# First v chunks in 384 and 128 columns, earlier weights, and GpSimd and VectorE work of block 0 in another order

## The chip, the cores and the metric

The kernel runs on all 8 cores of one Trainium2 chip, one sequence of the prompt and 16 rows of the sample per core, with no traffic between cores. The metric is the device time of the slowest core in microseconds. The runs shown have a median of 264.17 us (263.94 to 264.62).

## What is computed

One layer of a decoder trunk. Per token: RMS norm, one input projection of 1024 to 3072 columns (b, c, u, za, v, zb of 512 each), a gated short convolution on c*u, trailing means of v minus v with a small linear map, an output projection, the residual and a final RMS norm.

```python
proj = jnp.einsum('bsd,de->bse', h, w_in)
b_g, c_g, u, z_a, v, z_b = jnp.split(proj, ...)
cu = c_g * u;  yc = sum(conv_w[k] * up[:, k:k + s])          # 3 taps
y_a = b_g * yc * silu(z_a)
pooled = windowed mean of v (2, 4, 8, 16) - v                # one window per group of 128 channels
y_b = einsum(pooled, pool_w) * pool_scale * silu(z_b)
y = einsum(concat(y_a, y_b), w_out);  out = rmsnorm(x + y) * final_g
```

## The kernel before, in words

A core holds 2048 prompt tokens in 16 row blocks of 128 (x0 to x15), worked in four blocks of 512 tokens, and 64 sample tokens (row block 16, called S), worked inside block 0. The five engines run in parallel, each through its own list of instructions in order; they meet only at semaphores. All order is written out by hand.

**Start.** SyncE asks for the gain row, then x0 to x3, xs, consts and the sample's pool state (L1084 to L1088). GpSimd computes each row block's root (`rstd`, L949) and asks for the weights between the roots (`w_piece`, L939); its DMAs cast f32 to bf16. ScalarE squares each row block (`square`, L566), VectorE scales it (`first_normalise`, L738) into `xsb`, TensorE transposes it (L386) into two PSUM banks, and ScalarE and VectorE copy one bank each into `hT` (L592, L744). Between transposes TensorE runs dummy matmuls (`keep_busy`, L375). It also spreads the gain row over the partitions (L368).

**Block 0 on TensorE** (L494 to L533). All four v chunks (group 3, 2, 1, 0; a chunk is 8 matmuls of 512 columns at L424 into one of four banks `pP`), with the sample's transposes (L397) inside them; the sample's v chunks; the zb chunks; then for j = 0 to 3: u, `pool_map(0, 3 - j)` (L434, which waits for `pool_diff(0, 3 - j)` through `d_pl`), c, za, b, each of the four chunks followed by its sample chunk of 64 columns. A chunk waits until the chunk four places earlier has left its bank: b of j for c of j, for example. Then the output projection (L477) of row blocks 0 to 3 and S, with the transposes of x4 to x7 inside it.

**Block 0 on the others.** ScalarE copies v, u and zb, za through silu, and computes the first tap (L653). GpSimd makes the trailing sums (`window_sums`, L989) of the four groups, then of the sample; the buffers `s2buf` to `s16buf` are single, so a sum waits for the `pool_diff` that reads its buffer. It asks for `w_out` between them. VectorE does `pool_diff` (L751, L760, L763, L767) of the four groups ahead of the j loop, and in the loop `pool_out` (L773), `times_c` (L783), `conv` (L794 to L808); after j = 2 also the sample's four `pool_diff`. Then it normalises x4 and x5 (L728).

Blocks 1 to 3 repeat the pattern without a sample; the change doesn't touch them.

Of the kernel before, what the change touches and what calls it, by code (L numbers as in the profile page):

```python
# [13 lines left out]
NKC = 8  # L14
# [78 lines left out]
def build_program():  # L93
# [24 lines left out]
    with contextlib.ExitStack() as es:  # L118
# [117 lines left out]
        for b in range(4):  # L236
            CHUNKS += [(x, "v", g) for x in GROUP[b] for g in GS_DOWN]
            CHUNKS += [(x, "zb", g) for g in GS_DOWN for x in GROUP[b]]
            for j in range(4):
                CHUNKS += [(x, kind, j) for kind in ("u", "c", "za", "b") for x in GROUP[b]]  # L240
# [26 lines left out]
        a_ev = Count(sem("a_ev"), SUBS[:9])  # L267
# [7 lines left out]
        d_ev = Count(sem("d_ev"), range(4))  # L275
# [19 lines left out]
        m_x = [sem(f"m_x{i}") for i in range(NXS)]  # L295
        m_xs = sem("m_xs")
# [23 lines left out]
        def x_landed(gs):  # L320
            return (m_xs, 16) if gs == 16 else (m_x[gs % NXS], 16 * (gs // NXS + 1))
# [40 lines left out]
        def _(t):  # L362
# [27 lines left out]
            def transposes(gs, q):  # L390
                m = rows(gs)
                pe.wait_ge(d_xs.sem, d_xs.n(gs))
                if gs == 16:
                    pe.wait_ge(d_ev.sem, d_ev.n(2))
# [4 lines left out]
                ins.then_inc(pe_tr.up(gs), 1)  # L399

            def project(b, kind, i):
                c = (b, kind, i)
                place = PLACE[c]
                n = ntok(b)
                bank = pP[place % 4]
                if place >= 4:
                    was = CHUNKS[place - 4]
                    pe.wait_ge(evac(was).sem, evac(was).n(was))
                elif place < 2:
                    pe.wait_ge(d_g.sem, d_g.n(place))  # L410
                if kind == "v" and i < 2 and b in (1, 2, 3):
                    pe.wait_ge(d_th.sem, d_th.n(last_in_bank(b - 1, 1 - i)))
                piece, off, width = W_TABLE[COLS[kind] + 128 * i]
                pe.wait_ge(m_w[piece], 16)
                if kind == "v":
                    for gs in ([16] if b == S else range(4 * b, 4 * b + 4)):
                        if 8 <= gs < 16:
                            pe.wait_ge(*flipped(gs))
                            continue
                        pe.wait_ge(a_ev.sem, a_ev.n(gs))  # L420
                        if gs < 4:
                            pe.wait_ge(d_ev.sem, d_ev.n(gs))
# [22 lines left out]
            def out_matmul(b, gs, h, i):  # L445
# [12 lines left out]
                if i == 0:  # L458
                    pe.wait_ge(m_wo[side], 16)
                    before = bank_before(gs, h)  # L460
                    if before:
                        pe.wait_ge(d_th.sem, d_th.n(before))
                    else:
                        pe.wait_ge(d_ev.sem, d_ev.n(3))
# [85 lines left out]
        def _(t):  # L550
# [43 lines left out]

            def evacuate(gs):
# [65 lines left out]
            first_evacuate(0)  # L661
            square("x", 3)
            first_evacuate(1)
            first_evacuate(2)
            first_evacuate(3)
            square("x", 16)
            for g in GS_DOWN:
                take_v(0, g)
                if g == 1:
                    evacuate(16)  # L670
            for g in GS_DOWN:
                take_v(S, g)
            for g in GS_DOWN:
                take_zb(0, g)
                take_zb(S, g)
            for j in range(4):
# [3 lines left out]
                first_tap(S, j)  # L680
                take_za(0, j)
                take_za(S, j)
                if j == 2:
                    square("x", 4)
                    square("x", 5)
# [32 lines left out]
        def _(t):  # L718
# [149 lines left out]
            for gs in range(3):  # L868
                first_normalise(gs + 1)
                first_evacuate(gs)  # L870
# [4 lines left out]
            for g in GS_DOWN:  # L875
# [58 lines left out]
        def _(t):  # L934
# [9 lines left out]

            def rstd(kind, gs):
# [57 lines left out]
            w_piece(1)  # L1003
            rstd("x", 2)
            w_piece(2)
            w_piece(3)
            rstd("x", 3)
            w_piece(4)
            w_piece(5)
            w_piece(6)  # L1010
            t.dma_start(out=pw[:].rearrange("p g d -> p (g d)"), in_=pw_d).then_inc(m_pw, 16)
            rstd("x", 16)
# [3 lines left out]
            for g in GS_DOWN:  # L1016
                window_sums(0, g)
            w_out_half(0)
            w_out_half(1)
            for g in GS_DOWN:  # L1020
# [21 lines left out]
        def _(t):  # L1042
            sp = Engine(t)

            def load_x(gs):
                if gs == 16:
                    t.dma_start(out=xt_s[0:64, :], in_=xs_d[:, :]).then_inc(m_xs, 16)
                    return
# [36 lines left out]
            for gs in (0, 1, 2, 3, 16):  # L1085
                load_x(gs)
            t.dma_start(out=consts[:], in_=const_d).then_inc(m_const, 16)
            t.dma_start(out=v_ext_s[:, :, 0:240], in_=sp_d).then_inc(m_sp, 16)  # L1088
            sp.wait_ge(m_w[6], 16)
            load_x(4)  # L1090
            load_x(5)
            sp.wait_ge(m_w[7], 16)
            load_x(6)
            load_x(7)
            t.dma_start(out=fgb[:], in_=fg_d).then_inc(m_fg, 16)
# [98 lines left out]
```

## Time and profile before

| | |
|---|---|
| median of the runs | 264.17 us |
| profiled execution | 264.83 us |
| its span, slowest core (5) | 263.3 us |
| spans of the other cores | 260.4 to 263.0 us |
| TensorE busy | 250.6 us (95% of the span) |
| VectorE, ScalarE, GpSimd busy | 165.3, 97.2, 86.1 us |

A span runs from a core's first to its last instruction. In the timelines a row gives the start, the duration, the engine, the line, the operation with its tiles, and how many instructions are merged; in brackets stands the engine's idle time before the row and what ended it. A matmul's duration is a latency of a pipeline: the distance between starts tells the pace. The granted clock is the share of TensorE's full clock of 2.4 GHz that it was given; its other level is 1.2 GHz, 0.50.

### The profile page before, as it was taken

Reading aid. Unit: us, or ns where it says so; the run is one execution under the profiler, and the core shown is the slowest. Engines: PE = TensorE matmul, PEld = TensorE weight load, DVE = VectorE, ACT = ScalarE, POOL = GpSimd, SP = SyncE. Lnnn points to the kernel's source line nnn. Section 1 sums busy time; section 2 is a strip of 40 time slices with the busy share of each in tenths; the row PEclk is TensorE's granted clock in tenths of the full one; section 3 lists DMA queues with packets and bytes.
Section 4 is the critical chain, followed back from the end, with each engine's and each line's share of the span. In section 5 each row is a group of like instructions: output and inputs, shape, how many; then the busy total and the mean of one; then the engine's idle time right before and its main releaser. Section 6 shows DMA issues by size and latency. Waiting matters only on the chain.

```text
span 263.3 us, 4361 instructions; the slowest of 8 cores (260.4 to 263.3 us)
## 1 busy us (share of the span) xinstructions
PE 250.6 (95%) x1356; PEld 117.6 (45%) x1356; DVE 165.3 (63%) x276; ACT 97.2 (37%) x182; POOL 86.1 (33%) x108
## 2 busy tenths in 40 slices
PE   6969999999999999999989999999999999999990
PEld 2334555555455444444434444444444444444450
DVE  1652475667795754878867537888657326655484
ACT  4264332325445654343113452442134332222142
POOL 1377887002000598301001687000012981000011
PEclk9979999999999999999999999999999999999999
DMA  6999999999930697111102960111103300000025
GB/s 174 235 163 162 169 167 200 202 199 208 197 117 3 224 333 206 40 42 41 40 2 120 283 238 1 40 42 40 42 40 141 143 2 0 0 2 2 0 100 218
DMA packets 18584, 30.14 MB, mean 114 GB/s; under 512 B 11073, under 2 KB 12353, under 8 KB 17794
## 3 DMA queue, kind: packets, MB, share of 16 engines
q1 hardware_dynamic: 16546, 21.09, 25.8%
q0 software_dynamic: 1872, 8.52, 20.1%
q8 instruction: 11, 0.18, 0.3%
q10 hardware_dynamic: 144, 0.26, 0.3%
q14 instruction: 11, 0.09, 0.1%
HBM read 27.05 MB, written 9.24 MB: 138 GB/s over the span
## 4 chain that ended last, share of the span: by engine, by line
PE 83%; DVE 6%; DMA 4%; issue 3%; ACT 1%; SPq 0%; POOL 0%; POOLq 0%; DVEq 0%; ACTq 0%
PE pP L424 61%; PE pP L477 9%; PE pO L477 8%; DMA xt<-xp 4%; DVE xsb L728 1%; PE pW L434 1%; DVE sa L801 1%; PE pT L397 1%; PE pO L472 1%; PE pP L375 1%; DVE A L794 1%; ACT A L653 1%; DVE mix L773 1%; DVE cu_ext L783 0%; DVE xt L851 0%
## 5 line engine op out<-in xcount | busy, mean ns | idle before, releaser
L424 PE MATMUL pP<-hT,w_in_bf 128*128 128x512 bf16 x768 | 171.8, 379 | 0.8 <-DVE hT L744 0.7
L424 PEld LDWEIGHTS pP<-hT,w_in_bf 128*128 128x128 bf16 x768 | 73.9, 98 | 87.1 <-issue 1.4
L566 ACT ACTIVATE junk<-xt 128x1025 bf16<-128x1025 f32 (+1 forms) x32 | 33.9, 1058 | 42.9 <-DVE xt L821 35.0
L949 POOL TENSOR_TENSOR rh<-ssh,neghalf 128x1 f32<-128x1 f32 x16 | 8.8, 548 | 101.3 <-ACT junk L566 100.3
L477 PE MATMUL pO<-w_out_bf,mix 128*128 128x512 bf16 (+1 forms) x136 | 30.3, 373 | 1.1 <-DVE mix L805 1.1
L653 ACT ACTIVATE A<-cu_ext,consts_sb 128x512 f32<-128x512 f32 x16 | 11.5, 722 | 52.4 <-DVE cu_ext L783 50.0
L949 POOL TENSOR_TENSOR rx<-ssx,neghalf 128x1 f32<-128x1 f32 (+1 forms) x17 | 10.5, 620 | 62.3 <-ACT junk L566 62.2
L477 PE MATMUL pP<-w_out_bf,mix 128*128 128x512 bf16 (+1 forms) x128 | 28.4, 372 | 0.0
L989 POOL TENSOR_TENSOR s2buf<-v_ext 128x526 f32<-128x526 f32 (+3 forms) x16 | 23.0, 1435 | 1.8
L851 DVE SCALAR_TENSOR_TENSOR xt<-xt,rh,fgb 128x1024 f32<-128x1024 f32 x15 | 20.7, 1379 | 3.6 <-POOL rh L949 3.6
L794 DVE SCALAR_TENSOR_TENSOR A<-cu_ext,consts_sb,A 128x512 f32<-128x512 f32 x16 | 12.0, 752 | 14.9 <-ACT A L653 14.9
L477 PEld LDWEIGHTS pO<-w_out_bf,mix 128*128 128x128 bf16 x136 | 13.0, 98 | 16.2 <-issue 2.0
L477 PEld LDWEIGHTS pP<-w_out_bf,mix 128*128 128x128 bf16 x128 | 12.4, 98 | 13.8
L629 ACT ACTIVATE cu_ext<-pP 128x512 f32<-128x512 f32 x16 | 9.5, 595 | 22.8 <-PE pP L424 22.8
L728 DVE SCALAR_TENSOR_TENSOR xsb<-xt,rx,gb 128x1024 bf16<-128x1024 f32 (+1 forms) x13 | 16.5, 1278 | 1.6 <-POOL rx L949 1.6
L989 POOL TENSOR_TENSOR s4buf<-s2buf 128x524 f32<-128x524 f32 (+5 forms) x15 | 16.0, 1065 | 2.1
L821 DVE TENSOR_TENSOR xt<-pO,xt 128x512 f32<-128x512 f32 (+1 forms) x17 | 11.1, 670 | 7.6 <-PE pO L477 7.6
L821 DVE TENSOR_TENSOR xt<-pP,xt 128x512 f32<-128x512 f32 (+1 forms) x16 | 10.7, 671 | 8.0 <-PE pP L477 8.0
L620 ACT ACTIVATE sbz<-pP 128x512 f32<-128x512 f32 x16 | 9.6, 597 | 14.7 <-PE pP L424 14.3
L613 ACT ACTIVATE v_ext<-pP 128x512 f32<-128x512 f32 x16 | 9.5, 595 | 14.3 <-PE pP L424 14.3
L783 DVE TENSOR_TENSOR cu_ext<-pP,cu_ext 128x512 f32<-128x512 f32 x16 | 11.0, 684 | 5.8 <-PE pP L424 5.7
L797 DVE SCALAR_TENSOR_TENSOR A<-cu_ext,consts_sb,A 128x512 f32<-128x512 f32 x16 | 12.0, 751 | 2.0 <-DVE A L794 0.5
(98 smaller groups left out, 197.6 us busy)
## 6 DMA issues: line engine op xcount, KB each, us to landing
xt<-xp SPq DMA_DIRECT2D x16, 512.0 KB, 5.7
yp<-xt SPq DMA_DIRECT2D x15, 512.0 KB, 2.8
w_in_bf<-w_in POOLq DMA_DIRECT2D x4, 1024.0 KB, 26.5
w_out_bf<-w_out POOLq DMA_DIRECT2D x2, 1024.0 KB, 35.2
w_in_bf<-w_in POOLq DMA_DIRECT2D x4, 256.0 KB, 8.7
w_in_bf<-w_in POOLq DMA_DIRECT2D x2, 512.0 KB, 11.4
fgb<-fg SPq DMA_DIRECT2D x1, 512.0 KB, 31.2
v_ext_s<-sp SPq DMA_DIRECT2D x1, 480.0 KB, 15.1
```

The lines of the kernel that those rows point to most:

```text
L424: ins = t.matmul(bank[:, 0:n], lhsT=w_in[:, off + kc * width:off + kc * width + 128], rhs=hT_of(b)[:, kc, 0:n], start=(kc == 0), stop=(kc ...
L477: ins = t.matmul(out_bank(gs, h)[0:m, 0:n], lhsT=mix_of(b)[:, kc, c0:c0 + m], rhs=w_out[:, side, kc, lo:lo + n], start=(i == 0), stop=(i = ...
L566: t.activation(out=junk[0:m, 0:D + 1], in_=with_eps(gs), func=AF.Square, scale=1.0 / ROOT_D, accum_out=dst[0:m, gs:gs + 1]).then_inc(a_sq. ...
L653: t.activation(out=A_of(b, j), in_=cu(b, j, 0, ntok(b)), func=AF.Copy, scale=cw[:, 3 * j:3 * j + 1]).then_inc(a_t1.up((b, j)), 1)
L728: t.scalar_tensor_tensor(out=xsb[q][0:m, :], in0=xtile(gs)[0:m, :], scalar=rx[0:m, gs:gs + 1], in1=gb[0:m, :], op0=ALU.mult, op1=ALU.mult) ...
L783: t.tensor_tensor(out=cu_new(b, j), in0=bank_of(c), in1=cu_new(b, j), op=ALU.mult).then_inc(d_ch.up(c), 1)
L794: t.scalar_tensor_tensor(out=A, in0=cu(b, j, u, u + n), scalar=cw[:, 3 * j + 1:3 * j + 2], in1=A, op0=ALU.mult, op1=ALU.add).then_inc(d_ow ...
L797: t.scalar_tensor_tensor(out=A, in0=cu(b, j, 2 * u, 2 * u + n), scalar=cw[:, 3 * j + 2:3 * j + 3], in1=A, op0=ALU.mult, op1=ALU.add).then_ ...
L821: t.tensor_tensor(out=x, in0=out_bank(gs, h)[0:m, 0:cs.stop - cs.start], in1=x, op=ALU.add).then_inc(d_th.up((gs, h)), 1)
L851: t.scalar_tensor_tensor(out=xtile(gs)[0:m, :], in0=xtile(gs)[0:m, :], scalar=rh[0:m, gs:gs + 1], in1=fgb[0:m, :], op0=ALU.mult, op1=ALU.m ...
L949: t.tensor_tensor(out=dst[0:m, gs:gs + 1], in0=src[0:m, gs:gs + 1], in1=neghalf[0:m, :], op=ALU.pow).then_inc(done.up(gs), 1)
L989: ins = t.tensor_tensor(out=wsb[ww][:, lo:hi], in0=in0, in1=in1, op=ALU.add)
```

## The change

TensorE: the first projections are cut. v3 and v2 are computed for columns 0 to 383 (row blocks 0 to 2) ahead of row block 3's transposes, v1 behind them, then columns 384 to 511 of the three, then v0 whole. The sample's transposes move behind zb1, and its v and zb chunks behind zb0. ScalarE copies both halves of row block 2, ahead of x3's square; x5's square moves between the taps and za of j = 3, xs's square behind the v copies. GpSimd asks for weights 0 and 1 as soon as the gain row is in, weights come in 14 pieces instead of 10, and xs, the pool state, x4 to x7 and the final gain are asked for by GpSimd instead of SyncE. The sums of (0,3) stand ahead of the sample's root. VectorE does only `pool_diff(0, 3)` ahead of the sample's normalise, and the other three inside the j loop; `pool_out` stands behind the two `times_c`.

```diff
-W_PIECES = [[(COL_V + 128 * g, 128)] for g in GS_DOWN] + [[(COL_ZB + 256, 256)], [(COL_ZB, 256)]] + [
+W_PIECES = [[(COL_V + 128 * g, 128)] for g in GS_DOWN] + [[(COL_ZB + 128 * g, 128)] for g in GS_DOWN] + [
+    [(a + 128 * j, 128), (b + 128 * j, 128)] for j in range(2) for a, b in ((COL_U, COL_C), (COL_ZA, COL_B))] + [
     [(COL_U + 128 * j, 128), (COL_C + 128 * j, 128), (COL_ZA + 128 * j, 128), (COL_B + 128 * j, 128)]
-    for j in range(4)]
+    for j in range(2, 4)]
...
+            def project_first(i, lo, hi):
...
+                for gs in range(lo // 128, hi // 128):
+                    evacuated(gs)
...
+                    ins = t.matmul(bank[:, lo:hi], lhsT=w_in[:, off + kc * width:off + kc * width + 128],
+                                   rhs=hT[0][:, kc, lo:hi], start=(kc == 0), stop=(kc == NKC - 1))
...
             keep_busy(4)
+            project_first(3, 0, 384)
+            project_first(2, 0, 384)
             first_transposes(3)
-            for g in GS_DOWN:
-                project(0, "v", g)
-                if g == 1:
-                    transposes(16, 0)
+            project_first(1, 0, 384)
+            for g in (3, 2, 1):
+                project_first(g, 384, 512)
+            project_first(0, 0, 512)
+            for g in (3, 2, 1):
+                project(0, "zb", g)
+            transposes(16, 0)
+            project(0, "zb", 0)
             for g in GS_DOWN:
                 project(S, "v", g)
-            for g in GS_DOWN:
-                project(0, "zb", g)
                 project(S, "zb", g)
...
             first_evacuate(0)
+            first_evacuate(1)
+            first_evacuate_2()
             square("x", 3)
-            first_evacuate(1)
-            first_evacuate(2)
             first_evacuate(3)
-            square("x", 16)
             for g in GS_DOWN:
                 take_v(0, g)
...
+                if j == 3:
+                    square("x", 5)
                 take_za(0, j)
                 take_za(S, j)
...
             first_evacuate(3)
-            normalise(16, 0)
...
-            for g in GS_DOWN:
-                pool_diff(0, g)
+            pool_diff(0, 3)
+            normalise(16, 0)
             for j in range(4):
-                pool_out(0, 3 - j, pW[:, :], (0, 3 - j))
                 times_c(0, j)
                 times_c(S, j)
+                pool_out(0, 3 - j, pW[:, :], (0, 3 - j))
                 conv(0, j)
                 conv(S, j)
+                if j < 3:
+                    pool_diff(0, 2 - j)
                 if j == 2:
                     for g in GS_DOWN:
                         pool_diff(S, g)
...
             pool.wait_ge(p_id.sem, p_id.n("half"))
+            pool.wait_ge(m_g, 16)
+            w_piece(0)
+            w_piece(1)
             rstd("x", 0)
-            w_piece(0)
+            w_piece(2)
...
+            window_sums(0, 3)
+            rstd("x", 16)
+            window_sums(0, 2)
+            window_sums(0, 1)
+            w_piece(12)
+            window_sums(0, 0)
+            w_piece(13)
+            load_x(4)
+            load_x(5)
+            load_x(6)
             w_out_half(0)
+            load_x(7)
             w_out_half(1)
+            t.dma_start(out=fgb[:], in_=fg_d).then_inc(m_fg, 16)
             for g in GS_DOWN:
                 window_sums(S, g)
```

## Rows read from the trace of the kernel before

**Rows 1.** List of cores: span and mean granted TensorE clock.
```profile
core 5: 263.3 us, clock 0.992
```

**Rows 2.** The page's part 4: shares of the last chain by engine.
```profile
PE 83%; DVE 6%; DMA 4%; issue 3%; ACT 1%; SPq 0%; POOL 0%; POOLq 0%; DVEq 0%; ACTq 0%
```

**Rows 3.** That chain in order of time: start us, us, what.
```profile
2.34 10.32 DMA xt<-xp
```

**Rows 4.** Timeline of TensorE on core 5 at the start.
```profile
4.23 3.78 PE L368 MATMUL pP<-hT,ones_row 1*128 1x512 f32 x4
...
15.66 0.38 PE L386 MATMUL pT<-ident_bf,xsb 128*128 128x128 bf16 x4 [1.61 <-DVE xsb L738]
16.32 0.47 PE L386 MATMUL pO<-ident_bf,xsb 128*128 128x128 bf16 x4 [0.28 <-DVE xsb L738]
...
20.03 5.34 PE L424 MATMUL pP<-hT,w_in_bf 128*128 128x512 bf16 x24 [0.68 <-DVE hT L744]
```

**Rows 5.** Timeline of TensorE on core 0, ahead of j = 0.
```profile
35.39 1.89 PE L424 MATMUL pP<-hT,w_in_bf 128*128 128x512 bf16 x8 [1.46 <-DMA w_in_bf<-w_in]
```

**Rows 6.** Timeline of ScalarE at the start.
```profile
12.79 1.06 ACT L566 ACTIVATE junk<-xt 128x1025 bf16<-128x1025 f32 x1 [4.47 <-DMA xt<-xp]
...
16.14 0.60 ACT L592 ACTIVATE hT<-pT 128x512 bf16<-128x512 bf16 x1 [0.18 <-PE pT L386]
```

**Rows 7.** Timeline of TensorE, first round of the j loop.
```profile
38.69 0.38 PE L434 MATMUL pW<-pooled,pw_bf 128*128 128x512 bf16 x1
...
42.82 1.89 PE L424 MATMUL pP<-hT,w_in_bf 128*128 128x512 bf16 x8
44.55 0.40 PE L424 MATMUL pP<-hT_s,w_in_bf 128*128 128x64 bf16 x8
...
46.74 0.38 PE L434 MATMUL pW<-pooled,pw_bf 128*128 128x512 bf16 x1
```

**Rows 8.** Timeline of GpSimd, 6 to 46 us.
```profile
6.76 0.73 POOL L939 DMA_DIRECT2D w_in_bf<-w_in  x1
...
22.96 1.10 POOL L989 TENSOR_TENSOR s2buf<-v_ext 128x526 f32<-128x526 f32 x1
...
38.50 0.80 POOL L989 TENSOR_TENSOR s2buf<-v_ext_s 128x288 f32<-128x288 f32 x1 [0.88 <-DVE pooled L763]
...
42.77 0.80 POOL L989 TENSOR_TENSOR s8buf<-s4buf 128x64 f32<-128x64 f32 x1
...
45.10 0.32 POOL L989 TENSOR_TENSOR s2buf<-v_ext_s 128x64 f32<-128x64 f32 x1
```

**Rows 9.** DMA queues: packets from 2 to 12 us, then 12 to 14.
```profile
q1 hardware_dynamic: 839, 2.36, 96.5%
...
q0 software_dynamic: 101, 0.20, 55.8%
```

**Rows 10.** The page's part 2: GB/s in 40 slices of 6.6 us.
```profile
GB/s 174 235 163 162 169 167 200 202 199 208 197 117 3 224 333 206 40 42 41 40 2 120 283 238 1 40 42 40 42 40 141 143 2 0 0 2 2 0 100 218
```

**Rows 11.** Timeline of VectorE, 28 to 48 us.
```profile
28.78 0.83 DVE L760 TENSOR_TENSOR tmpfix<-s16buf,invcnt 128x15 f32<-128x15 f32 x1
...
37.06 0.69 DVE L751 SCALAR_TENSOR_TENSOR pooled<-s2buf,v_ext 128x512 bf16<-128x512 f32 x1
37.86 0.16 DVE L760 TENSOR_TENSOR tmpfix<-s2buf,invcnt 128x1 f32<-128x1 f32 x1
38.12 0.16 DVE L763 TENSOR_TENSOR pooled<-tmpfix,v_ext 128x1 bf16<-128x1 f32 x1
...
47.41 0.74 DVE L773 SCALAR_TENSOR_TENSOR mix<-pW,consts_sb,sbz 128x512 bf16<-128x512 f32 x1
```

**Rows 12.** Timeline of TensorE at the end of block 0.
```profile
73.00 0.61 PE L397 MATMUL pT<-ident_bf,xsb 128*128 128x128 bf16 x8 [0.32 <-DVE xsb L728]
```

**Rows 13.** Stretch 16.5 to 19.9, cores 5 and 1: PEclk is third from last.
```profile
16.50:19.90 3.40, 2.85 (x16) 1.49 (x13) 2.19 (x5) 1.12 (x3) 2.23 (x5) 0.50 1.01 142
...
16.50:19.90 3.40, 2.41 (x17) 1.07 (x16) 2.07 (x4) 1.63 (x3) 2.27 (x5) 1.00 0.98 125
```

More of the change, by code:

```diff
@@ L236, in build_program @@
         for b in range(4):
-            CHUNKS += [(x, "v", g) for x in GROUP[b] for g in GS_DOWN]
-            CHUNKS += [(x, "zb", g) for g in GS_DOWN for x in GROUP[b]]
+            CHUNKS += [(b, "v", g) for g in GS_DOWN]
+            for g in GS_DOWN:
+                CHUNKS += [(b, "zb", g)]
+            if b == 0:
+                CHUNKS += [(S, kind, g) for g in GS_DOWN for kind in ("v", "zb")]
             for j in range(4):
@@ L295, in build_program @@
         m_x = [sem(f"m_x{i}") for i in range(NXS)]
+        m_xq = [sem(f"m_xq{i}") for i in range(4, 8)]
         m_xs = sem("m_xs")
@@ L320, in x_landed @@
         def x_landed(gs):
-            return (m_xs, 16) if gs == 16 else (m_x[gs % NXS], 16 * (gs // NXS + 1))
+            if gs == 16:
+                return m_xs, 16
+            if gs in range(4, 8):
+                return m_xq[gs - 4], 16
+            return m_x[gs % NXS], 32 if gs in range(8, 12) else 16
         def out_bank(gs, h):
@@ L399, in transposes, with evacuated @@
                 ins.then_inc(pe_tr.up(gs), 1)
+            def evacuated(gs):
+                pe.wait_ge(a_ev.sem, a_ev.n(gs))
+                if gs in (0, 1, 3):
+                    pe.wait_ge(d_ev.sem, d_ev.n(gs))
+            def project_first(i, lo, hi):
+                c = (0, "v", i)
+                bank = pP[PLACE[c]]
+                if PLACE[c] < 2:
+                    pe.wait_ge(d_g.sem, d_g.n(PLACE[c]))
+                for gs in range(lo // 128, hi // 128):
+                    evacuated(gs)
+                piece, off, width = W_TABLE[COLS["v"] + 128 * i]
+                pe.wait_ge(m_w[piece], 16)
+                for kc in range(NKC):
+                    ins = t.matmul(bank[:, lo:hi], lhsT=w_in[:, off + kc * width:off + kc * width + 128],
+                                   rhs=hT[0][:, kc, lo:hi], start=(kc == 0), stop=(kc == NKC - 1))
+                if hi == 512:
+                    ins.then_inc(pe_ch.up(c), 1)
             def project(b, kind, i):
@@ L593, in first_evacuate, with first_evacuate_2 @@
                              func=AF.Copy).then_inc(a_ev.up(gs), 1)
+            def first_evacuate_2():
+                for h in range(2):
+                    act.wait_ge(pe_tr.sem, pe_tr.n((2, h)))
+                    t.activation(out=hT[0][:, 4 * h:4 * h + 4, 256:384], in_=first_bank(2, h),
+                                 func=AF.Copy).then_inc(a_ev.up((2, 0) if h == 0 else 2), 1)
             def evacuate(gs):
@@ L661, in _ @@
             first_evacuate(0)
+            first_evacuate(1)
+            first_evacuate_2()
             square("x", 3)
-            first_evacuate(1)
-            first_evacuate(2)
             first_evacuate(3)
-            square("x", 16)
             for g in GS_DOWN:
                 take_v(0, g)
-                if g == 1:
-                    evacuate(16)
+            square("x", 16)
+            for g in (3, 2, 1):
+                take_zb(0, g)
+            evacuate(16)
+            take_zb(0, 0)
             for g in GS_DOWN:
                 take_v(S, g)
-            for g in GS_DOWN:
-                take_zb(0, g)
                 take_zb(S, g)
@@ L943, in w_out_half, with load_x @@
                             in_=wout_d[:, h * NKC * 512:(h + 1) * NKC * 512]).then_inc(m_wo[h], 16)
+            def load_x(gs):
+                t.dma_start(out=xt[gs][:, :], in_=xp[gs * 128:(gs + 1) * 128, :]).then_inc(m_xq[gs - 4], 16)
             def rstd(kind, gs):
@@ L1015, in _ @@
             w_piece(9)
-            for g in GS_DOWN:
-                window_sums(0, g)
+            t.dma_start(out=pw[:].rearrange("p g d -> p (g d)"), in_=pw_d).then_inc(m_pw, 16)
+            t.dma_start(out=v_ext_s[:, :, 0:240], in_=sp_d).then_inc(m_sp, 16)
+            w_piece(10)
+            w_piece(11)
+            window_sums(0, 3)
[8 more added lines that the diff above has]
+            load_x(6)
             w_out_half(0)
+            load_x(7)
             w_out_half(1)
+            t.dma_start(out=fgb[:], in_=fg_d).then_inc(m_fg, 16)
             for g in GS_DOWN:
@@ L1084, in _ @@
             t.dma_start(out=gain_row, in_=ng_d).then_inc(m_g, 16)
-            for gs in (0, 1, 2, 3, 16):
+            for gs in range(4):
                 load_x(gs)
             t.dma_start(out=consts[:], in_=const_d).then_inc(m_const, 16)
[L1088 to L1095, printed above, removed]
+            sp.wait_ge(m_w[len(W_PIECES) - 1], 16)
             load_sample_halves()
```

37 lines of the change are left out of this document (13 added, 24 removed).

## The prediction

> **What bounds the kernel now.** I read the list of cores first [rows 1]: core 5 is the longest with 263.3 us. The profiled execution took 264.83 us, so 1.5 us lie around core 5's span; the runs shown have a median of 264.17, 0.66 below it. The sums below are shifts against core 5, and I add them to 264.17. The chain that ended last is TensorE for 83% of the span [rows 2]. From 20 us on, TensorE is full on every core, so only two things count: when the projections begin, and every microsecond that TensorE waits afterwards. The chain in order of time says what opens it: x block 2, asked for at 2.34, lands 10.32 us later [rows 3]. In the timeline of the start [rows 4] TensorE stands idle 1.61 us for block 2, transposes it until 16.8, fills time with dummy matmuls (L375), transposes block 3, and projects from 20.03. On core 5 the weights were never late, but core 0 waited 1.46 us for the piece of j = 0 [rows 5]. That is the kind of wait that the change aims at.
>
> **Start.** ScalarE's square of block 2 began at 12.79 and its second half was through the transposes at 16.32 + 0.47 = 16.8: 4.0 us from square to transposed [rows 4, 6]. In the new order ScalarE copies both halves of block 2 (0.60 us each [rows 6]), and the first projection can start near 17.5. Only then is block 3 squared. The same 4.0 us bring its transposes to an end at 21.5; TensorE meanwhile has two chunks of 384 columns to do. A chunk of 512 takes 44.55 - 42.82 = 1.73 us [rows 7], so 384 columns take 1.30 and 128 take 0.43. The split adds 24 weight loads; eight matmuls of 64 columns with their loads fit into 0.40 us [rows 7], 0.05 each, as long as a 128-column matmul, so I cost them at nothing. Behind 21.5 there remain 384 + 3 x 128 + 512 columns: 1.3 + 1.3 + 1.73 = 4.3, ending at 25.8. Before it was 20.03 + 4 x 1.73 = 26.95. With block 2 landing as before the gain is 1.1 us.
>
> It will not land as before. Pieces 0 and 1 are now asked for as soon as the gain row is in, where the first went out at 6.76 [rows 8]. TensorE spreads that row at 4.23 [rows 4], behind dummies; I take 3 us as the time of the request. Until 12 us the software queue (GpSimd's) moved nothing, and SyncE's took the whole of the DMA; from 12 to 14 the software queue's packets took 56% of it [rows 9]. The first request came at 6.76, so it took some 5 us to become traffic. Asked for at 3, weights flow from about 8 and take half of each engine while blocks 2 and 3 are under way. The price is bounded by 0 and by the two pieces' own time: 2 x 256 KB at the 165 GB/s of the stretch in which weights flow alone [rows 10] is 3.1 us. I take 1.5 us, since not all of it meets block 2. The Trainium skill (DMA: Bandwidth & Descriptors, Latency and other measured facts) puts the first byte of a GpSimd request at about 1 us; by that the weights would meet blocks 0 and 1 as well and the price is nearer to 3. The row speaks for 5 us. Net start: -1.1 + 1.5 = **+0.4** (-1.1 to +2.0).
>
> **The sample's transposes.** The sample's normalise now stands behind pool_diff(0,3) on VectorE, and its root behind the sums of (0,3) on GpSimd. Counted from the end of block 3's transposes, chunk v3 is complete at 1.3 + 0.43 = 1.7, copied by 2.7, and GpSimd's four sums end 4.9 us later, at 7.6 (they began at 22.96 and let pool_diff start 0.8 ahead of its second step at 28.78 [rows 8, 11]). pool_diff starts 0.1 later; its steps take 0.8 + 0.3 + 0.3 with GpSimd quiet, while the 15-column product alone took 0.83 with GpSimd busy, against 0.16 [rows 11]. GpSimd goes on to (0,2) here, so I take the busy value for it and for the halo copy: the normalise starts near 10.6, lasts 1.3, and the transposes can start at 12.0. TensorE arrives at 4.3 + 3 x 1.73 = 9.5. **+2.5** (1.2 to 3.0).
>
> **pool_diff moved into the j loop.** This is the term that decides. The product for group 2 - j is issued behind both convs of j, but TensorE's pool_map at j + 1 still stands right behind the u chunks, and it waits for that result. Before, all four were done by 38.3 [rows 11], ahead of the first pool_map at 38.69 [rows 7]. Now: VectorE leaves the sample's conv at 47.41 [rows 11]; it cannot leave earlier, since conv needs TensorE's b chunk (42.82 to 44.55). Then pool_diff: 37.06 to 37.86 for the first step, to 38.12 for the second, 0.16 for the third and 0.1 to TensorE: 1.3 us. pool_map(0,2) would start at 48.75, against 46.74. The loop's period is 10.05 instead of 8.05 us: TensorE idles 2.0 us, its c, za and b chunks queued behind, for each of three rounds. **+6.0**; with GpSimd busy each round would cost 2.7 (8.0). The old pool_out in that place used 0.7 us of VectorE's slack and moves into its wait for the first tap, so it costs nothing.
>
> **The sample's sums.** window_sums(S,3) overwrites the buffer s2buf that (0,0) left, so GpSimd waits for pool_diff(0,0): the row at 38.50 follows VectorE's product at 38.12 directly [rows 8, 11]. That product now comes at the end of j = 2. Behind it VectorE has the four sample pool_diffs in its queue, which wait for GpSimd's ten sums: 38.50 to 45.42, 6.9 us. Some of them ran beside VectorE's work (0.80 for 64 columns at 42.77, 0.32 at 45.10 [rows 8]); with VectorE waiting I estimate 6.1 for the ten, taking two such excesses off. Counted from pool_map(0,0), times_c(0,3) starts at 0.1 + 6.1 + 0.3 = 6.5, and TensorE's b chunk, which needs the bank of c, at 7.3 (0.7 for 512 columns, as in the row at 37.06, and 0.1) instead of 42.82 - 38.69 = 4.1. **+3.1** (4.0 with the 6.9).
>
> **The end of block 0.** The first tap now follows that late c, and the square of x5 (1.1 us [rows 6]) stands between the taps and take_za. VectorE comes to normalise(4) about 0.8 us later against TensorE than before, where TensorE waited 0.32 for it [rows 12]. **+0.8** (0.4 to 1.3). The reordered weights and x4 to x7 come in one queue; the weight pieces gain time by what is moved behind them, and TensorE is 10 us later anyway, so no wait is left there and none is saved on core 5.
>
> **The clock.** Behind the idle 1.61 us core 5's granted clock stood at 0.50 from 16.5 to 19.9, half of 2.4 GHz, while core 1 kept 1.00 in that stretch [rows 13]. 3.4 us at half the clock cost 1.7 us. The changed kernel has five waits of 2.0 us or more. I take two falls: **+3.4** (0 to 8.5).
>
> **Sum**: 0.4 + 2.5 + 6.0 + 3.1 + 0.8 + 3.4 = 16.2; 264.17 + 16.2 = 280.4 us. Blocks 1 to 3 are only moved.
>
> **Rivals.** (a) The clock doesn't fall, the weights disturb block 2 by 0.8 less and the sample's transposes wait 0.4 less: 16.2 - 3.4 - 0.8 - 0.4 = 11.6, 275.8 us. For it: the idle times are broken up by work and core 1 kept its clock. (b) The clock falls nearly each time and block 2 is late by the full 3 us: 16.2 + 3.4 + 1.5 = 21.1, 285.3 us; all eight cores count through the slowest. (c) Other side, faster: VectorE's wait for GpSimd and TensorE's wait for pool_diff are covered, and early chunks and early weights keep their gain, -1.3: 262.9 us. It decides from the point where pool_diff reaches TensorE by 46.74; the row at 47.41 says VectorE isn't even free then. (d) The early start does nothing and stalls cancel: no change, for the same reason improbable.
>
> **How the numbers follow.** Forecast 0.50, (a) 0.28, (b) 0.18, (c) 0.03, (d) 0.01. The range reaches from just under (a) to just over (b): 274 to 286. A measurement of this kernel can tell about 0.3% from no change. Slower 0.96, same 0.01, faster 0.03.
>
> **What would show it.** In the changed trace: pool_map with an idle time of about 2.0 us behind VectorE's pooled, three times; one idle of 3 us ahead of the b chunk of j = 3, released by VectorE's cu_ext, with GpSimd's s2buf of the sample starting only at the end of j = 2; about 2.5 us ahead of the sample's transposes. The first projection starts near 19 at 384 columns, and software-queue traffic begins near 8. The prediction is wrong if pool_map doesn't wait, or if the sample's sums still start ahead of the j loop; the size hangs most on the granted clock behind the waits.

## The result and the profile after

The changed kernel takes 277.55 us in the median (276.88 to 278.16), against 264.34 us for the kernel before on the same chip: a ratio of 1.050 (1.0472 to 1.0529), 13.2 us slower. The forecast was 280.4 (274 to 286), counted from a median of 264.17, which with a fourth run is 264.34. The profiled execution took 278.16 us; core 0 is now the longest, where core 5 was [rows 1].

List of cores, kernel after:

```profile
core 0: 276.4 us, clock 0.979
core 1: 274.8 us, clock 0.985
core 2: 272.2 us, clock 0.993
core 3: 273.6 us, clock 0.991
core 4: 275.6 us, clock 0.981
```

Cores 5 to 7 lie at 274.4 to 275.1 with 0.985. The spans go roughly with the granted clock: that is the first thing to see here. The shares of the last chain (the page's part 4), against [rows 2]:

```profile
PE 73%; DVE 9%; issue 5%; POOL 4%; DMA 3%; ACT 2%; SPq 0%; POOLq 0%; DVEq 0%; ACTq 0%
```

TensorE fell from 83 to 73%, and GpSimd, which had 0% of the chain, has 4%. Where they entered is told by TensorE's waits on core 0 (total us, times, longest):

```profile
PE pW L459 <- DVE pooled L801: 6.0, 3, 2.0
PE pP L449 <- DVE cu_ext_s L821: 3.3, 1, 3.3
PE pT L404 <- DVE xsb L766: 2.3, 1, 2.3
```

The timeline of TensorE on core 0 puts them in place; it answers to [rows 4, 7, 12]:

```profile
16.16 2.76 PE L425 MATMUL pP<-hT,w_in_bf 128*128 128x384 bf16 x16
...
23.91 5.34 PE L449 MATMUL pP<-hT,w_in_bf 128*128 128x512 bf16 x24
31.51 0.39 PE L404 MATMUL pT<-ident_bf,xsb 64*128 64x64 bf16 x8 [2.25 <-DVE xsb L766]
...
39.24 0.38 PE L459 MATMUL pW<-pooled,pw_bf 128*128 128x512 bf16 x1
...
49.44 0.58 PE L459 MATMUL pW<-pooled,pw_bf 128*128 128x512 bf16 x1 [1.99 <-DVE pooled L801]
49.82 3.41 PE L449 MATMUL pP<-hT,w_in_bf 128*128 128x512 bf16 x8
...
61.33 0.38 PE L459 MATMUL pW<-pooled,pw_bf 128*128 128x512 bf16 x1 [1.98 <-DVE pooled L801]
...
71.56 0.38 PE L459 MATMUL pW<-pooled,pw_bf 128*128 128x512 bf16 x1 [1.98 <-DVE pooled L801]
...
79.19 1.77 PE L449 MATMUL pP<-hT,w_in_bf 128*128 128x512 bf16 x6 [3.33 <-DVE cu_ext_s L821]
...
82.05 4.38 PE L503 MATMUL pO<-w_out_bf,mix 128*128 128x512 bf16 x16
...
86.38 0.61 PE L404 MATMUL pT<-ident_bf,xsb 128*128 128x128 bf16 x8
```

A round without a half clock lasts 71.56 - 61.33 = 10.2 us where it lasted 8.05 [rows 7]: the 1.98 in brackets and 0.2 on top. Most of the 0.2 is the way of counting: the bracket begins where the row before ends, 0.40 after its start, while without a wait the next row starts 0.23 after it (46.51 and 46.74 on core 5 before). The projections start at 16.16, where core 5 before had 20.03 [rows 4] and core 0 before 17.35, and all four v chunks are done at 23.91, where zb begins. The row at 49.82 takes 3.41 us for eight matmuls that else take 1.89: half clock. The last row has no wait at all, where 0.32 stood before [rows 12].

What VectorE did ahead of the second pool_map (its timeline), the counterpart of [rows 11]:

```profile
47.96 0.68 DVE L789 SCALAR_TENSOR_TENSOR pooled<-s8buf,v_ext 128x512 bf16<-128x512 f32 x1
48.75 0.17 DVE L798 TENSOR_TENSOR tmpfix<-s8buf,invcnt 128x7 f32<-128x7 f32 x1
49.02 0.17 DVE L801 TENSOR_TENSOR pooled<-tmpfix,v_ext 128x7 bf16<-128x7 f32 x1
```

TensorE had ended its u chunk at 47.46 (47.06 + 0.40), and VectorE only began the product at 47.96. Its last row released pool_map. Then the sums of the sample; timeline of GpSimd, against [rows 8]:

```profile
71.52 0.79 POOL L1033 TENSOR_TENSOR s2buf<-v_ext_s 128x288 f32<-128x288 f32 x1 [31.07 <-DVE pooled L801]
...
77.33 0.36 POOL L1033 TENSOR_TENSOR s2buf<-v_ext_s 128x64 f32<-128x64 f32 x1
```

GpSimd stood 31 us with nothing but this wait ahead of it, from 40.4 on, since the buffer s2buf was free only behind pool_diff(0,0). Its ten sums then take 6.2 us, and VectorE's times_c of j = 3 stands behind them.

The clock is seen in two windows of the same stretch, core 0 and then core 2 (the granted clock is third from last):

```profile
49.50:52.90 3.40, 3.40 (x9) 1.23 (x10) 0.00 (x0) 0.00 (x0) 0.00 (x0) 0.50 0.98 173
...
49.50:52.90 3.40, 3.40 (x31) 1.84 (x30) 2.82 (x5) 1.67 (x4) 0.00 (x0) 1.00 0.98 205
```

Core 2, with the same waits, kept 2.4 GHz, and core 0 had 1.2 GHz. Core 0 was at half clock in three such stretches (32.4, 49.5 and 80.2 us), core 4 in two; cores 1, 5, 6 and 7 had one of 6.8 us near 75, which began inside the wait of 3.3 us; core 3 had one, core 2 none. The spans are in that order. The stretches differ in what they cost, since a slow TensorE waits less elsewhere: from the end of the v chunks to block 1, core 0 lost 3.5 us against core 2 by its three, and not three times 1.7 (it starts block 1 at 100.48 and core 2 at 96.25, and 0.7 of that was there at the end of the v chunks).

### The profile page after: what moved, and what is told of

The parts are those of the page before. It is cut to its first block, busy times and chain, and to the rows that moved or that the text cites. A ratio compares the mean times of both kernels' runs of the same rounds, so it can differ in the third digit from the quotient of the medians.

```text
span 276.4 us, 4391 instructions; the slowest of 8 cores (272.2 to 276.4 us)
## 1 busy us (share of the span) xinstructions
PE 253.0 (92%) x1356; PEld 119.6 (43%) x1380; DVE 163.1 (59%) x275; ACT 98.0 (35%) x183; POOL 90.8 (33%) x119
## 4 chain that ended last, share of the span: by engine, by line
PE 73%; DVE 9%; issue 5%; POOL 4%; DMA 3%; ACT 2%; SPq 0%; POOLq 0%; DVEq 0%; ACTq 0%
PE pP L449 52%; PE pO L503 9%; PE pP L503 9%; DMA xt<-xp 3%; DVE xsb L766 2%; PE pW L459 1%; POOL s2buf L1033 1%; DVE pooled L789 1%; POOL s4buf L1033 1%; DVE A L832 1%; ACT A L690 1%; DVE xsb L776 1%; PE pT L404 1%; DVE sa L839 1%; POOL s8buf L1033 1%
## 5 line engine op out<-in xcount | busy, mean ns | idle before, releaser
L449 PE MATMUL pP<-hT,w_in_bf 128*128 128x512 bf16 x718 | 166.4, 384 | 4.5 <-DVE cu_ext_s L821 3.3
L449 PEld LDWEIGHTS pP<-hT,w_in_bf 128*128 128x128 bf16 x736 | 71.7, 99 | 88.6 <-issue 7.2
L1033 POOL TENSOR_TENSOR s2buf<-v_ext 128x526 f32<-128x526 f32 (+3 forms) x16 | 21.6, 1348 | 1.8 <-ACT v_ext L650 0.2
L503 PEld LDWEIGHTS pO<-w_out_bf,mix 128*128 128x128 bf16 x136 | 13.2, 99 | 16.6 <-issue 2.7
L503 PEld LDWEIGHTS pP<-w_out_bf,mix 128*128 128x128 bf16 x128 | 12.3, 97 | 13.8
L666 ACT ACTIVATE cu_ext<-pP 128x512 f32<-128x512 f32 x16 | 9.5, 595 | 23.9 <-PE pP L449 23.9
L766 DVE SCALAR_TENSOR_TENSOR xsb<-xt,rx,gb 128x1024 bf16<-128x1024 f32 (+1 forms) x13 | 16.5, 1278 | 0.0
```

Source lines behind the costliest of these rows:

```text
L503: ins = t.matmul(out_bank(gs, h)[0:m, 0:n], lhsT=mix_of(b)[:, kc, c0:c0 + m], rhs=w_out[:, side, kc, lo:lo + n], start=(i == 0), stop=(i = ...
L766: t.scalar_tensor_tensor(out=xsb[q][0:m, :], in0=xtile(gs)[0:m, :], scalar=rx[0:m, gs:gs + 1], in1=gb[0:m, :], op0=ALU.mult, op1=ALU.mult) ...
L1033: ins = t.tensor_tensor(out=wsb[ww][:, lo:hi], in0=in0, in1=in1, op=ALU.add)
```

## The experiments

Ratios are against the kernel before in the same series, with 95% intervals, and can differ by some tenths of a per cent from the quotient of two medians; what a difference in spans is worth in a ratio is 0.38% per us.

**Theory.** Four things make the loss: each pool_diff moved into the j loop costs TensorE 2.0 us (6.0); the sample's sums behind pool_diff(0,0) cost 3.3; the sample's transposes cost 2.25; and idle times bring falls of the clock. **Rivals.** The loss comes mostly from the start (weights against x), or the falls come from something other than the idles.

**e1: VectorE's three pool_diff back ahead of the loop.** Everything else of the change stays.

```diff
             normalise(16, 0)
+            for g in (2, 1, 0):
+                pool_diff(0, g)
             for j in range(4):
...
-                if j < 3:
-                    pool_diff(0, 2 - j)
```

> The changed kernel with pool_diff of groups 2, 1 and 0 ahead of the j loop again, behind the sample's normalise; all else stays. Theory (VectorE's order is the cost): the three waits of 2.0 us ahead of pool_map and the one of 3.3 us ahead of the b chunk of j = 3 go, the sample's sums run beside the loop again, and with the waits go most of the falls of the clock, 3.5 us or so: 277.5 - 9.3 - 3.5 = 264.7 us. The wait of 2.2 us at the sample's transposes stays. Rival (the start and the reordered DMA requests are the cost): it stays above 270 us, with waits for w_in.

Measured: 265.69 us, ratio 1.0042 (1.0016 to 1.0068). Of TensorE's waits in block 0 of core 7, the longest core, one of over 1.0 us is left:

```profile
PE pT L404 <- DVE xsb L766: 2.6, 2, 2.3
```

These few lines make 12 of the 13 us (1.050 - 1.0042 of 264.75): the loop's waits, the sums' wait and most half clocks go with them. The rival that blames the start falls here, as the start is that of the changed kernel. What stays is the 2.25 at the sample's transposes, and behind it a fall on some cores. Windows of cores 7 and 4:

```profile
30.00:38.00 8.00, 5.56 (x75) 3.35 (x76) 6.29 (x11) 2.49 (x9) 7.56 (x8) 0.79 1.06 200
...
30.00:38.00 8.00, 5.75 (x87) 3.87 (x89) 6.29 (x11) 2.80 (x11) 7.56 (x8) 1.00 1.06 198
```

Cores 5, 6 and 7 have such a fall, with spans of 263.7, 262.4 and 264.4 us; the other five lie at 262.5 to 262.8, so on core 6 it cost nothing that shows.

**e2: only the sample's four pool_diff out of the way**, behind the loop; the three of block 0 stay in it.

```diff
-                if j == 2:
-                    for g in GS_DOWN:
-                        pool_diff(S, g)
+            for g in GS_DOWN:
+                pool_diff(S, g)
```

> The changed kernel with the sample's four pool_diff behind the j loop instead of behind j = 2; the other three stay in the loop. Theory: VectorE's times_c(0,3) is no longer queued behind GpSimd's ten sums, so the 3.3 us ahead of the b chunk of j = 3 go and the three waits of 2.0 us stay; with one fall of the clock less 277.5 - 3.3 - 1.7 = 272.5 us (274.2 if no fall goes with it). Rival: the sums, which still start late, now hold up the sample's pool map or normalise(4), and the time stays within 1 us of 277.5.

Measured: 274.06 us, 1.0354 (1.0332 to 1.0376). The wait of 3.3 is gone, and the others stand as they were; waits of core 6, the longest:

```profile
PE pW L459 <- DVE pooled L801: 5.9, 3, 2.0
PE pT L404 <- DVE xsb L766: 3.1, 2, 2.3
```

The median falls by 3.5 us against the changed kernel (1.46% by the ratios, 3.9 us), so the wait of the sums was wholly on the path, and the three of 2.0 are independent of it. Cores 3 and 6, with two stretches at half clock, have 271.2 and 272.5 us, the other six 269.1 to 270.4. I had expected 272.5 if a fall went with the wait; it didn't on the slowest core.

**e3: the kernel before with VectorE's loop part alone.** Start, requests and TensorE's order are those of before.

```diff
-            for g in GS_DOWN:
-                pool_diff(0, g)
+            pool_diff(0, 3)
...
-                pool_out(0, 3 - j, pW[:, :], (0, 3 - j))
                 times_c(0, j)
                 times_c(S, j)
+                pool_out(0, 3 - j, pW[:, :], (0, 3 - j))
                 conv(0, j)
                 conv(S, j)
+                if j < 3:
+                    pool_diff(0, 2 - j)
```

> The kernel before with nothing but VectorE's part of the loop changed: pool_diff(0, 2 - j) behind the convs of j, pool_out behind the two times_c. Start, weights and requests are those of before. Theory: all of the loss that the waits explain comes with this alone: 264.3 + 3 x 2.0 + 3.3 = 273.6 us, and with one or two falls of the clock 275.3 to 277. Rival (most of the loss comes from the start and the DMA): under 270 us.

Measured: 275.95 us, 1.0447 (1.0382 to 1.0511). Waits of core 0:

```profile
PE pW L434 <- DVE pooled L763: 5.9, 3, 2.0
PE pP L424 <- DVE cu_ext_s L783: 3.3, 1, 3.3
PE pP L424 <- DMA w_in_bf<-w_in: 1.7, 1, 1.7
```

The same two waits come without the new start: the three of 2.0 on each core, the other at 3.3 on six cores and 3.5 on two. The rest of the change together adds 0.5% to this at the medians, within the intervals.

**e4: the waits filled.** The changed kernel with extra dummy matmuls (work that nothing reads) on TensorE ahead of the sample's transposes, of three pool_map and of b of j = 3. If the half clock comes from the idles, it goes, and the waits themselves stay as time.

```diff
+            def fill(n):
+                for _ in range(n):
+                    t.matmul(pT[:, :].bitcast(F32), lhsT=w_in[:, 0:128], rhs=hT[0][:, 0, :], start=True, stop=True)
...
+            fill(9)
             transposes(16, 0)
...
+                if j > 0:
+                    fill(8)
...
+                    if (kind, j) == ("b", 3):
+                        fill(14)
```

> The changed kernel with dummy matmuls of 512 columns where TensorE waits: 9 ahead of the sample's transposes, 8 ahead of each of the last three pool_map, 14 ahead of the b chunk of j = 3. They fill 1.7 to 3.0 us of each wait, and the waited-for work comes no sooner. Theory (the granted clock falls behind these waits and costs the slowest core 3.4 to 5.1 us): the clock stays at 1.00 on all cores through the loop and the time is 277.5 - 4 = 273.5 us. Rival (a fall costs nothing, because TensorE waits again anyway): within 0.8 us of 277.5, or longer.

Measured: 274.95 us, 1.0386 (1.0364 to 1.0408), with the spans of all cores at 271.8 to 273.1. Timeline of core 0:

```profile
44.99 1.89 PE L389 MATMUL pT<-hT,w_in_bf 128*128 128x512 bf16 x8
...
47.15 0.38 PE L464 MATMUL pW<-pooled,pw_bf 128*128 128x512 bf16 x1 [0.27 <-DVE pooled L811]
```

Windows of core 1, which is the longest, in the loop:

```profile
40.00:60.00 20.00, 19.48 (x146) 9.69 (x145) 12.78 (x32) 4.77 (x12) 0.87 (x2) 1.00 1.02 211
```

against core 0 of the changed kernel:

```profile
40.00:60.00 20.00, 17.25 (x126) 8.50 (x125) 11.74 (x29) 4.77 (x12) 0.45 (x1) 0.91 1.02 210
```

The matmuls fill the time in which pool_map waited, and no core's clock falls in block 0's loop. Nothing else was changed, and the kernel gains 1.1% (2.6 us by the medians, 3.0 by the ratios). So the half clock does come from the idles, and it made about 3 of the 13 us on the slowest core; the other 10 are the waits less the gain of the start.

Which idles it comes behind can be counted in the profiled executions of the changed kernel, e1, e2 and e3 (eight cores each). Behind the wait of 3.3 us (3.5 on two cores of e3) it fell on 10 of 16 cores, behind the 2.2 to 2.3 at the sample's transposes on 8 of 24, and behind the 2.0 at pool_map in 6 of 72 cases, all at the first of the three waits.

**e6: e1, and the sample's normalise ahead of pool_diff(0,3)** on VectorE, as it was before.

```diff
-            pool_diff(0, 3)
             normalise(16, 0)
-            for g in (2, 1, 0):
+            for g in GS_DOWN:
                 pool_diff(0, g)
```

> The kernel of e1_diffs_ahead with one step moved: the sample's normalise ahead of pool_diff(0,3) on VectorE, the other three behind it, all ahead of the j loop. Theory: the sample's transposes wait for VectorE's queue (0.8 + 0.9 + 0.3 + 0.8 us of pool_diff(0,3) with GpSimd busy). The wait of 2.2 us goes, TensorE being there at about 29 us with the operand ready at about 29, and with it the one fall of the clock that three cores showed: 265.7 - 2.2 - 1.2 = 262.3 us, faster than the kernel before by some 0.9%. Then the start and the weights are shown to be worth about 2 us. Rival (GpSimd's root of the sample, behind the sums of (0,3), is what ends last): a wait of over 1 us stays and the time is 264 us or more.

Measured: 265.98 against 265.3 us in this series, ratio 0.9987 (0.9957 to 1.0018). The medians lean one way and the ratio the other, so no difference from the kernel before can be told, where 262.3 us was expected. The wait at the sample's transposes shrank from 2.25 to 0.7. On core 4 the normalise began only at 27.08, released by the root that stands behind the sums, and took 1.99 us beside GpSimd's sums, where it had taken 1.27. But a new one stands later, on each core (0.3 to 2.3 us); timeline of core 4:

```profile
68.52 3.61 PE L503 MATMUL pO<-w_out_bf,mix 128*128 128x512 bf16 x16 [2.33 <-DMA w_out_bf<-w_out]
```

In the changed kernel w_out had landed by the time, as TensorE came to these matmuls only at 82.05. The requests of x4 to x6 stand ahead of it in GpSimd's queue since the change.

**e7: e6 with the start in its old order** (whole chunks of 512 columns behind all four row blocks), and the new requests.

```diff
-            project_first(3, 0, 384)
-            project_first(2, 0, 384)
             first_transposes(3)
-            project_first(1, 0, 384)
-            for g in (3, 2, 1):
-                project_first(g, 384, 512)
-            project_first(0, 0, 512)
+            for g in GS_DOWN:
+                project_first(g, 0, 512)
```

(ScalarE's and VectorE's copies go back with it.)

> The kernel of e6_sample_normalise_first with the start of TensorE, ScalarE and VectorE as before: whole v chunks behind block 3's transposes, block 3's square ahead of the copies, block 2's second half copied by VectorE. The requests stay those of the change. Theory (the split is what gains): with blocks 2 and 3 landing near 11 and 14 us the v chunks end at 14 + 5.1 + 6.9 = 26 us against 11 + 12.7 = 23.8 with the split, so it is 1.5 to 2.2 us longer than e6. Rival (the reordered requests alone gain, since the wait for the piece of j = 0 is gone): within 0.5 us of e6.

Measured: 1.0051 (1.0023 to 1.0079), so the split is worth 0.6% by the ratios (1.7 us; the medians are 1.1 us apart) where weights are asked for early. Its core 1 shows what the split hides:

```profile
18.88 0.48 PE L395 MATMUL pW<-ident_bf,xsb 128*128 128x128 bf16 x4 [2.71 <-DVE xsb L772]
...
20.91 3.57 PE L425 MATMUL pP<-hT,w_in_bf 128*128 128x512 bf16 x8 [0.78 <-DVE hT L778]
```

2.71 us for row block 3, and eight matmuls then at 1.2 GHz. Part of the price is the clock: the three cores with such a stretch (0, 1 and 7) have spans of 264.7 to 266.0 us, the other five 261.1 to 262.8.

**e8: e6 with weights 0 to 3 asked for behind the roots**, as they were before.

```diff
-            pool.wait_ge(m_g, 16)
-            w_piece(0)
-            w_piece(1)
             rstd("x", 0)
-            w_piece(2)
+            w_piece(0)
             rstd("x", 1)
-            w_piece(3)
-            w_piece(4)
+            w_piece(1)
             rstd("x", 2)
+            w_piece(2)
+            w_piece(3)
+            w_piece(4)
```

> The kernel of e6_sample_normalise_first with weight pieces 0, 1, 2 and 3 asked for behind the roots again (0 behind block 0's, 1 behind block 1's, 2 to 4 behind block 2's), the split start kept. Theory of the prediction (early weights take their share from blocks 2 and 3): block 2 lands up to 1.5 us and block 3 about 2 us earlier; but piece 1 lands near 18 instead of 16 us and the second chunk waits for it, so the time is between 0.5 us below and 1.5 us above e6. Rival (early weights delay nothing): blocks 2 and 3 land at the same times and it is 1 to 2 us longer than e6, all of it a wait for w_in.

Measured: 1.0048 (1.002 to 1.0076), so beside the split the early requests are worth 0.6% by the ratios (1.6 us; 0.7 by the medians). The DMA's issues of core 0, row block 3 (KB, us to landing), in e6:

```profile
xt<-xp SPq DMA_DIRECT2D x1, 512.0 KB, 11.8
```

and in e8:

```profile
xt<-xp SPq DMA_DIRECT2D x1, 512.0 KB, 8.4
```

Over the eight cores, block 2 landed at 10.9 us in the mean in e6 and 10.5 in e8, block 3 at 14.3 and 12.3. So early weights delay block 3 by 2.0 us in the mean (core 0, shown above, is one of the cores with the most), and the split hides it. The 0.4 for block 2 is too small to be told from nothing in one execution each, with 3 us between the cores. Without early weights two cores wait over 1 us for weights, core 1 of e8:

```profile
21.63 6.17 PE L425 MATMUL pP<-hT,w_in_bf 128*128 128x384 bf16 x40 [1.98 <-DMA w_in_bf<-w_in]
```

and core 7 with 1.6 us. The longest core of e8 is another one, core 3 with 264.8 us: it waits 2.8 us for w_out (2.3 is the most in e6) and then falls to half clock, so not all of e8's loss is a wait of the v chunks.

**e10: the split start alone on the kernel before**, requests as they were: the third corner.

```diff
+            project_first(3, 0, 384)
+            project_first(2, 0, 384)
             first_transposes(3)
-            for g in GS_DOWN:
-                project(0, "v", g)
-                if g == 1:
-                    transposes(16, 0)
+            project_first(1, 0, 384)
+            for g in (3, 2, 1):
+                project_first(g, 384, 512)
+            transposes(16, 0)
+            project_first(0, 0, 512)
```

> The kernel before with the start of the change alone: v3, v2 and v1 in 384 and 128 columns, block 2 copied by ScalarE ahead of block 3's square; the sample's transposes behind v1's 128 columns. Requests, weights and VectorE's loop are those of before. Theory (the start gains only with the weights): pieces 0 and 1 land at 16.5 to 18 us, so the second chunk waits for its piece, and what is gained is waited for again at the piece of j = 0, which landed at 33.6 to 36.6 us: within 0.5% of the kernel before, with waits for w_in of 1 to 3 us on each core. Rival (the split gains by itself): 0.5% or more faster than before.

Measured: 1.002 (0.9993 to 1.0047). Its early chunks wait for their weights, here on core 4:

```profile
17.71 2.76 PE L416 MATMUL pP<-hT,w_in_bf 128*128 128x384 bf16 x16 [2.28 <-DMA w_in_bf<-w_in]
```

Five of the eight cores wait 1.3 to 2.3 us there. But e10 is no clean corner: at its new place the sample's transposes wait 0.4 to 1.1 us on every core, where the kernel before had no wait, and its block 2 landed at 12 us or later on three cores. So what the runs show is that neither part alone gained in these forms, and that early weights and split together are 0.6% ahead of either left out (e6 against e7 and e8); against e10 the intervals overlap.

**e9: e6 with half 0 of w_out asked for ahead of x6**, to see whether the wait found in e6 held back its gain.

```diff
             load_x(5)
-            load_x(6)
             w_out_half(0)
+            load_x(6)
             load_x(7)
```

> The kernel of e6_sample_normalise_first with one request moved: the first half of w_out ahead of x6 instead of behind it. In e6 all eight cores waited 0.3 to 2.3 us for w_out at the output projection of block 0. Theory (the DMA's queue of weights has become the bound of block 0): x6 took 1.3 us of the queue, so w_out lands that much earlier, the waits shrink to under 1 us and the time falls by 0.5 to 1.0 us against e6 in its ratio to the kernel before, to 0.995 to 0.997. Rival (the sum of all requests is the bound, and the second half or x6 then comes last): the wait moves to a later place and the ratio stays at 0.999.

Measured: 264.15 against 264.67 us, ratio 0.9968 (0.9942 to 0.9994). Against e6 this is 0.2% in another series, with intervals that overlap; the wait itself is clear. No core waits for w_out any more; core 4 at the same place:

```profile
66.97 3.62 PE L503 MATMUL pO<-w_out_bf,mix 128*128 128x512 bf16 x16
```

This version beats the changed kernel clearly and the kernel before by 0.3%, just clear of noise: the spans are 259.8 to 261.9 us. Of the change it keeps the start, the requests and TensorE's order, without VectorE's order.

## Why the prediction was right, and where it was wrong

| step | forecast | measured, core 0 after against core 5 before |
|---|---|---|
| start | +0.4 | -3.1 |
| sample's transposes | +2.5 | +2.25 |
| pool_diff in the loop | +6.0 | +5.95 |
| the sample's sums, b of j = 3 | +3.1 | +3.33 |
| end of block 0 | +0.8 | +0.5 (core 2) |
| clock | +3.4 | +3.5 (core 0 against core 2, which had no fall) |
| the rest: stops beyond their wait, small waits | none | some +0.9 |
| sum | 16.2 | 13.3; the spans differ by 276.4 - 263.3 = 13.1 |

Timelines of TensorE, where block 1's projections start on core 5 before and on core 0 after:

```profile
87.16 15.70 PE L424 MATMUL pP<-hT,w_in_bf 128*128 128x512 bf16 x72
...
100.48 9.88 PE L449 MATMUL pP<-hT,w_in_bf 128*128 128x512 bf16 x44
```

They lie 13.3 us apart, so all of the loss is in block 0. The forecast's sum is 2.9 us too long. The start alone makes -3.5 of that; what was not forecast (+0.9) hides a part of it.

**The loop, right.** The step that was said to decide did: three waits of 1.98 to 1.99 for a forecast of 2.0, on every core. VectorE's three steps took the time of the rows with GpSimd quiet, and it was quiet, as its row at 71.52 shows. The period of 10.2 us was forecast as 10.05. e1 and e3 show the term by itself, taken away and put in alone.

**The sample's sums, right.** 3.33 for 3.1 (its own terms, 7.3 - 4.1, give 3.2); the ten sums took 6.2 us for the 6.1 that I had estimated. e2 took this term away alone.

**The sample's transposes, right.** 2.25 for 2.5. VectorE's copy beside GpSimd, which I had costed at the busy value, took 0.83 us, as did the 15-column product. In the timeline of VectorE, kernel after:

```profile
28.14 0.83 DVE L798 TENSOR_TENSOR tmpfix<-s16buf,invcnt 128x15 f32<-128x15 f32 x1
...
29.35 0.83 DVE L805 COPY v_ext<-v_ext 128x15 f32<-128x15 f32 x1
```

Both end as the sum that GpSimd was running ends (at 28.93 and 30.15). The same copy took 0.18 at 49.30, with GpSimd idle. For the product, one shape can be compared: its 7 columns took 0.17 at 48.75 with GpSimd idle, and 0.81 on core 4 of e6 beside GpSimd's sums. The Trainium skill (SBUF — State Buffer, Who interferes with whom) says that a VectorE instruction with two inputs in SBUF contends with a GpSimd instruction that reads it; by that, the traces agree (0.81 against 0.17).

**The start, wrong.** "Net start: -1.1 + 1.5 = +0.4" failed, by 3.5 us; the first projection, forecast near 19, started at 16.16. Measured at the end of the v chunks, it is 23.91 on core 0 after against core 5 before, whose timeline has

```profile
25.30 0.40 PE L397 MATMUL pT<-ident_bf,xsb 64*128 64x64 bf16 x8
25.64 1.90 PE L424 MATMUL pP<-hT,w_in_bf 128*128 128x512 bf16 x8
27.38 1.40 PE L424 MATMUL pP<-hT_s,w_in_bf 128*128 128x64 bf16 x32
```

that is 27.38, less 0.34 for the sample's transposes inside: 27.04. Two terms were off. The first, "With block 2 landing as before the gain is 1.1 us", was costed from core 5, where block 2 landed at 12.7 us [rows 3]. The chain of the kernel after opens with

```profile
2.36 8.81 DMA xt<-xp
```

and so 1.5 us sooner, although weights were asked for ahead of it. Over the cores before it had landed between 9.4 and 12.7, late on two only; after, between 9.0 and 11.5. Which core gets a landing at 12 to 13 us changes between executions: core 5 in e6, core 4 in e8, cores 3 and 7 in e3, cores 1, 5 and 7 in e10. I took one core's draw for its property. How many cores get one is another matter. Where weights 0 and 1 are asked for behind the roots (before, e3, e8, e10) each of the four profiled executions has a late core, 8 of 32 in all; where they are asked for first (after, e1, e2, e4, e6, e7, e9) it is 1 core of 56. That fits with the early requests taking the late landings away, which the slowest core would feel most; why they would isn't shown. On core 0 the end of the v chunks moved only from 24.36 to 23.91, and in the mean of the eight cores from 25.0 to 23.9: the early start gains 1.1 us there, and 3.1 on the slowest. The second was the price of the early weights on block 2, 1.5 us: e8 puts it at 0.4, no more than the noise. Their larger price is on block 3, 2.0 us, and the split keeps that off the path: with these requests it is worth 1.7 us (e7), against the old requests and the old start nothing that can be told (e10, with its new wait for the sample). Some half of the -3.1 is block 2's landing, 1.5.

The time of the software queue's traffic was nearly right. DMA queues of core 0 after (packets, MB, share), from 2 to 8.8 us and then to 11 us:

```profile
q1 hardware_dynamic: 398, 1.47, 87.1%
...
q0 software_dynamic: 79, 0.16, 56.3%
q1 hardware_dynamic: 104, 0.39, 50.3%
```

Asked for at 3.04, it moved nothing until some 8.8; the forecast had 8, and the other cores have 7.4 to 8.9. By the rule of the Trainium skill named ahead (DMA: Bandwidth & Descriptors, Latency and other measured facts), about 1 us, the rows disagree here too.

**The end of block 0, wrong in size.** "+0.8 (0.4 to 1.3)" came out as no wait on core 0, where TensorE was itself slow at half clock (that is part of why its falls cost less than 1.7 each), and as 0.79 on core 2, which kept its clock (0.32 before): +0.5 there. Core 2's timeline:

```profile
82.08 0.61 PE L404 MATMUL pT<-ident_bf,xsb 128*128 128x128 bf16 x8 [0.79 <-DVE xsb L766]
```

**The clock, right in kind; its size was luck.** "I take two falls: +3.4". Core 0 had three, and by the distance to core 2 they cost 3.5 us: 1.2, 1.7 and 0.7, since at half clock TensorE came later to two places where core 2 waited 0.46 and 0.79 us, and waited there not at all. Too few falls and too high a price each made the right sum. e4 shows 3 us coming back when the waits are filled, as then the next slowest core counts.

**Rivals.** Rival (a), without falls, gives 275.8, 1.8 us from the measured time, nearer than the forecast with 2.9. Its two smaller points went the right way (block 2 less disturbed, 2.1 for the sample's transposes), but its main one, that the clock doesn't fall, holds on core 2 alone; its nearness comes from the start's miss. That the total lies well within the range is the range's width of 12 us as much as the terms. Rival (b) had the clock falling nearly each time and block 2 late by 3 us, and neither came; rivals (c) and (d) fell.

**The experiments' own misses.** In e6 I had expected the whole of the sample's wait as gain, and looked for no new bound. The wait for w_out stood ready behind it. e9, which moves one request, took it away; the ratio went down by 0.2% with it, within the noise against e6.

Left open: why core 2 kept its clock through the same idles, and what makes block 2 land late on some cores, fewer of them with early weights.

## What to carry to other kernels

Before moving a step to a later place in an in-order queue, find who waits for it in the next round, and what its input buffer holds back: here one single buffer tied GpSimd's sums of the sample to the last pool_diff of block 0, and VectorE's next product to these sums. Cost a start from all cores and not from the slowest alone, since the latest landing of one execution may be a draw of that execution; then look in how many executions of each version any core has one. And where a wait was removed without a gain, look for the next transfer in the same queue before giving up.

## What was not expected of the hardware

- Idles of 2.0 us, with work on both sides, were followed by 1.2 GHz on some cores and not on others in the same program (0.50 on core 0 and 1.00 on core 2 in the windows above). Dummy matmuls in these idles, leaving 0.27 us at pool_map, kept the clock at 1.00 through the loop. The wait of 3.3 us was followed by a fall in 10 of 16 cases, the waits of 2.0 in 6 of 72.
- Requests on the software queue took some 8.8 - 3.04 = 5.8 us to become traffic (4.4 on core 2) while the hardware queue was full, and then took half of it.
- Weights asked for early delayed block 3, the last in the hardware queue, by 2.0 us in the mean, while 0.4 for block 2 is within the noise. Late landings of block 2 (12 us or more) stood on 8 of 32 cores without them and on 1 of 56 with them.
